# A two-pass decoder layer on eight cores: gate and w_o tiles as seven block products in fp16, and the mixer in another order

**Profiler page.** One profiled execution on the slowest core, in us unless ns is written; L12 is line 12 of the kernel. 1 busy time (PEld: TensorE's weight loads), 2 busy tenths in 40 slices (PEclk: granted clock), 3 DMA queues, 4 the chain that ended last, 5 costly groups with the idle time before them and its releaser, 6 DMA issues.

```text
span 3077.0 us, 41184 instructions; the slowest of 8 cores (3026.2 to 3077.0 us)
## 1 busy us (share of the span) xinstructions
PE 2944.9 (96%) x14114; PEld 1380.8 (45%) x14244; DVE 1467.7 (48%) x2154; ACT 1021.4 (33%) x1791; POOL 124.5 (4%) x239
## 2 busy tenths in 40 slices
PE   5999999999798999999999999999999999699997
PEld 2445544444344544444444444444444444244446
DVE  6414122744663122533676545333336677565647
ACT  2212244133332343034665555555411112111133
POOL 0000000000000000000000000000000000000000
PEclk9789999999899999999999999999999999899998
DMA  7546766667885656434998676666756675995674
GB/s 167 100 71 91 119 104 131 147 141 176 188 193 93 113 96 151 83 79 87 206 214 177 126 177 143 127 134 132 172 96 133 137 164 110 182 203 106 138 153 164
DMA packets 187162, 424.99 MB, mean 138 GB/s; under 512 B 19408, under 2 KB 113872, under 8 KB 157008
## 3 DMA queue, kind: packets, MB, share of 16 engines
q0 software_dynamic: 33840, 245.91, 47.6%
q1 hardware_dynamic: 116256, 142.89, 15.6%
q10 hardware_dynamic: 36864, 33.57, 3.2%
HBM read 588.47 MB, written 71.30 MB: 214 GB/s over the span
## 4 chain that ended last, share of the span: by engine, by line
PE 86%; DMA 6%; DVE 3%; issue 2%; SPq 2%; ACT 1%; DVEq 0%; ACTq 0%; POOL 0%; POOLq 0%
PE pb L525 42%; PE pb L329 35%; PE pb L606 3%; PE pb L534 2%; PE pb L378 2%; DMA out<-rowH 2%; DMA rowH<-h_keep 1%; DMA slot<-w_in 1%; SPq L1587 1%; DMA rowX<-x 1%; PE pb L341 1%; DMA f<-x 1%; DVE pt L943 1%; DMA pB<-pBp 0%; PE pb L356 0%
## 5 line engine op out<-in xcount | busy, mean ns | idle before, releaser
L329 PE MATMUL pb<-u,slot 128*128 128x512 bf16 x4311 | 978.4, 387 | 14.9 <-ACT gsa L678 7.5
L329 PEld LDWEIGHTS pb<-u,slot 128*128 128x128 bf16 x4416 | 437.6, 99 | 547.2 <-issue 93.6
L525 PE MATMUL pb<-rawH,wslot 128*128 128x512 f16 x1952 | 445.6, 381 | 3.2 <-ACT qp L819 3.1
L819 ACT ACTIVATE qp<-pb 128x512 f32<-128x512 f32 x342 | 202.8, 593 | 670.7 <-PE pb L525 657.9
L525 PE MATMUL pb<-rawU,wslot 128*128 128x512 f16 x1696 | 384.2, 379 | 0.1
L943 DVE TENSOR_TENSOR qp<-qp,pb 128x512 f32<-128x512 f32 x192 | 131.9, 687 | 385.7 <-ACT qp L819 239.6
L525 PEld LDWEIGHTS pb<-rawH,wslot 128*128 128x128 f16 x1952 | 191.7, 98 | 238.4 <-issue 12.9
L525 PEld LDWEIGHTS pb<-rawU,wslot 128*128 128x128 f16 x1696 | 165.8, 98 | 200.4 <-issue 0.5
L829 ACT ACTIVATE qp<-qp 128x512 f32<-128x512 f32 x192 | 121.0, 630 | 209.2 <-DVE qp L943 181.7
L525 PE MATMUL pb<-S4a,wslot 128*128 128x512 f16 x656 | 162.6, 393 | 27.2 <-DVE f L943 27.2
L525 PE MATMUL pb<-S2a,wslot 128*128 128x512 f16 x656 | 155.9, 381 | 6.1 <-ACT qp L819 4.4
(11 more groups left out here) (173 smaller groups left out, 2803.9 us busy)
## 6 DMA issues: line engine op xcount, KB each, us to landing
wslot<-w_up POOLq DMA_DIRECT2D x64, 1024.0 KB, 9.1
slot<-w_in POOLq DMA_DIRECT2D x56, 1024.0 KB, 12.3
wslot<-w_dn POOLq DMA_DIRECT2D x56, 1024.0 KB, 9.4
hid_keep<-st ACTq DMA_DIRECT2D x256, 128.0 KB, 6.0
slot<-w_cv POOLq DMA_DIRECT2D x18, 1024.0 KB, 10.0
slot<-w_o POOLq DMA_DIRECT2D x16, 1024.0 KB, 8.6
rowX<-x SPq DMA_DIRECT2D x64, 256.0 KB, 8.3
h_keep<-f SPq DMA_DIRECT2D x16, 1024.0 KB, 12.9
```

The source lines that it names most:

```text
L329: inst = e.matmul(bk, lhsT=w[:, k * n + c0:k * n + c0 + 128], rhs=rhs(k), start=(k == 0), stop=(k == nk - 1))
L525: inst = e.matmul(bk, lhsT=wslots[n % 3][:, blk, k, :], rhs=rhs[:, k, :], start=(start and k == 0), stop=(k == 7), skip_group_check=not start)
L819: e.activation(out=qp[at % 6], in_=banks[3 * (n % 2) + src], func=AF.Copy).then_inc(act_done, T.up("act", "r%d" % (i + 1), n))
```

**Old kernel.**

| | before |
|---|---|
| time, median of 3 runs | 3059.31 us (3057.57 to 3059.96) |
| profiled execution, slowest core, span | 3077.0 us (no other time is recorded for that execution) |
| spans of the eight cores | 3026.2 to 3077.0 us |
| busy: TensorE / VectorE / ScalarE | 96% / 48% / 33% |
| TensorE matmuls, weight loads | 14114, 14244 |
| mean granted clock, core 6 | 0.973 |
| share of the chain of waits: TensorE | 86% |

**Reference program.**

```python
u = rms_norm(h, g_pre_mix)
z_pool, v_conv, g_conv, gate_a, gate_b = split(u @ w_in)      # 1024, 1024, 1024, 2048, 2048 columns
y_a = causal_multiscale_pool(z_pool, w_pool_grp, scale) @ w_pool_out
y_b = conformer_conv(v_conv, g_conv, ...) @ w_conv_out        # GLU, 31 taps, LayerNorm, silu
m = sigmoid(gate_a) * y_a + sigmoid(gate_b) * y_b
h = h + rms_norm(m @ w_o, g_post_mix)
u = rms_norm(h, g_pre_mlp)
f = square(relu(u @ w_up)) @ w_down
h = h + rms_norm(f, g_post_mlp)
# h: 16 meta tokens + 2048 tokens, 2048 channels; d_ff 8192; one layer
```

**Patch.** For each of the 16 gate tiles of a pass, for w_o's tiles 1 to 7 in pass 0 and 1 to 6 in pass 1, the four output blocks (2 halves x 2 output blocks, 16 inner blocks) are made from seven products of 8 matmuls instead of eight. The operands are sums and differences of the quarters of u (or m), made once per pass by VectorE, and of the weight tile, made by VectorE in every tile (`m_sums`, `m_last`). ScalarE copies the accumulating bank three times (r1, r2, r3), and VectorE adds a copy to another bank (`m_combine`). These tiles lie in slots of 12 KB, three of them; the 16 tiles ahead of the gates in slots of 9216 bytes, four of them. The data of u, m and w_in, w_o are fp16 instead of bf16. The convolution of channel groups 0 to 3 moves ahead of the gates. All ga tiles come before the pooled projection, and the gb tiles lie among the tiles of both projections; each gate multiplies its projection in place. The row buffers of x are split into four (`rowN`, next u) and five (`rowX`, residual) instead of six for both.

```diff
-    GATES = [(kind, t) for t in range(8) for kind in ("ga", "gb")]
-    FRONT = [[("v", 0), ("g", 0), ("z", 0), ("v", 1), ("g", 1), ("z", 1), ("v", 2), ("g", 2), ("v", 3), ("g", 3),
-              ("z", 2), ("z", 3)] + GATES,
-             [(kind, t) for t in range(4) for kind in ("v", "g")] + [("z", t) for t in range(4)] + GATES]
+    FRONT = [[("v", 0), ("g", 0), ("z", 0), ("v", 1), ("g", 1), ("v", 2), ("g", 2), ("v", 3), ("g", 3), ("z", 1),
+              ("cv", 0), ("cv", 1), ("z", 2), ("cv", 2), ("cv", 3), ("z", 3)],
+             [(kind, t) for t in range(4) for kind in ("v", "g")]
+             + [("z", 0), ("z", 1), ("cv", 0), ("cv", 1), ("z", 2), ("cv", 2), ("cv", 3), ("z", 3)]]
+    MIX = [("ga", 0), ("cv", 4), ("ga", 1), ("cv", 5), ("ga", 2), ("cv", 6), ("ga", 3), ("cv", 7), ("ga", 4), ("ga", 5),
+           ("ga", 6), ("ga", 7), ("po", 0), ("gb", 0), ("po", 1), ("gb", 1), ("po", 2), ("po", 3), ("co", 0), ("gb", 2),
+           ("gb", 3), ("co", 1), ("gb", 4), ("gb", 5), ("co", 2), ("gb", 6), ("gb", 7), ("co", 3)]
+    WO = [("wo", t) for t in range(8)]
+    def operands(kind, s):
+        if kind == "u":
+            a = [u_of[s][:, h, 8 * b:8 * b + 8, :] for h in range(2) for b in range(2)]
+            return a + [su[0], su[1], a[2], su[2]]
+        a = [M[s][:, 8 * b:8 * b + 8, h, :] for h in range(2) for b in range(2)]
+        return a + [sm[0], sm[1], a[2] if s == 0 else sm[3], sm[2]]
...
+            for n, (kind, t) in enumerate(FRONT[s] + MIX + WO):
+            off = 9216 * (n % 4) if n < 16 else 12288 * ((n - 16) % 3)
...
+            def m_product(q, name, bk, start, rhs, blk):
+                w = tile6[tile_no[q]]
+                for k in range(8):
+                    inst = e.matmul(bk, lhsT=w[:, blk, k, :], rhs=rhs[:, k, :], start=(start and k == 0), stop=(k == 7),
+                                    skip_group_check=not start)
+                inst.then_inc(mm_done, T.up("mm", name, *q))
+            def m_head(q, a):
+                arrive(*q)
+                set_of[q] = 3 * side[0]
+                m_product(q, "P1", take(set_of[q], ("C21",) + q, "act"), True, a[0], 0)
+            def m_body(q, a, key):
+                b = set_of[q]
+                m_product(q, "P2", take(b + 1, ("C11",) + q, "dve"), True, a[1], 2)
+                e.wait_ge(act_done, T.at("act", "r1", *q))
+                e.wait_ge(dve_done, T.at("dve", "T2", *q))
+                e.wait_ge(dve_done, T.at("dve", "S", key, q[1], 1, 1))
+                m_product(q, "P6", banks[b], False, a[5], 5)
+                m_product(q, "P5", take(b + 2, ("C12",) + q, "dve"), True, a[4], 4)
+                e.wait_ge(act_done, T.at("act", "r2", *q))
+                e.wait_ge(dve_done, T.at("dve", "S", key, q[1], 3, 1))
+                e.wait_ge(dve_done, T.at("dve", "T3", *q))
+                m_product(q, "P7", banks[b], False, a[6], 1)
+            def m_tail(q, a, key):
+                b = set_of[q]
+                e.wait_ge(act_done, T.at("act", "r3", *q))
+                e.wait_ge(dve_done, T.at("dve", "T4", *q))
+                m_product(q, "P4", banks[b], False, a[3], 2)
+                e.wait_ge(dve_done, T.at("dve", "C22", *q))
+                e.wait_ge(dve_done, T.at("dve", "S", key, q[1], 2, 1))
+                m_product(q, "P3", banks[b + 2], False, a[7], 3)
+                leave(*q)
...
+            def m_sums(q):
+                e.tensor_tensor(out=w[:, 4, :, :], in0=w[:, 1, :, :], in1=w[:, 0, :, :], op=ALU.subtract)
+                e.tensor_tensor(out=w[:, 5, :, :], in0=w[:, 3, :, :], in1=w[:, 4, :, :], op=ALU.subtract)
+                e.tensor_tensor(out=w[:, 1, :, :], in0=w[:, 3, :, :], in1=w[:, 1, :, :], op=ALU.subtract)
+            def m_last(q):
+                e.wait_ge(mm_done, T.at("mm", "P2", *q))
+                e.tensor_tensor(out=w[:, 2, :, :], in0=w[:, 2, :, :], in1=w[:, 5, :, :], op=ALU.subtract)
+            def m_combine(q, name):
+                r, mm = {"C11": ("r1", "P2"), "C22": ("r3", "P5"), "C12": ("r2", "P3")}[name]
+                e.wait_ge(act_done, T.at("act", r, *q))
+                e.wait_ge(mm_done, T.at("mm", mm, *q))
+                part = m_part(q, name)
+                add(part, part, bank_of(*(("C11",) if name == "C11" else ("C12",)), *q), name, *q)
...
+                def pool_gate(j, h):
+                    at = M[s][:, j, h, :]
+                    e.tensor_tensor(out=at, in0=bank_of("ya", s, h, j), in1=at, op=ALU.mult)
+                def conv_gate(j, h):
+                    bk = bank_of("yb", s, h, j)
+                    e.tensor_tensor(out=bk, in0=bk, in1=gs[j // 2 % 2][:, j % 2, h, :], op=ALU.mult)
+                def conv_add(j, h):
+                    at = M[s][:, j, h, :]
+                    add(at, bank_of("yb", s, h, j), at, "m", s, h, j)
...
# VectorE, start of pass 1 (behind the residual chain and the u2 work)
-            for j in range(8):
-                pool(j)
-            for n in range(16):
+            pool(0)
+            pool(1)
+            for j in range(2):
+                pool(2 + j)
+                for n in (2 * j, 2 * j + 1):
+                    sum_c(n)
+                    sum_q(n)
+            pool(4)
+            pool(5)
+            for which in range(3):
+                m_asum("u", 1, which, 0)
+                m_asum("u", 1, which, 1)
+            for n in range(4, 8):
                 sum_c(n)
                 sum_q(n)
...
+            e.wait_ge(mm_done, T.at("mm", "z", 1, 7, 1))
+            m_asum("u", 1, 3, 0)
+            m_asum("u", 1, 3, 1)
+            m_sums(("ga", 1, 0))
+            mixer(1, steps)
```

More of the change, by code:

```diff
@@ L200, in build_program, with quartered @@
+    def quartered(kind, t, s):
+        return kind in ("ga", "gb") or kind == "wo" and 0 < t < (8 if s == 0 else 7)
     tiles, tile_no = [], {}
     for s in range(NPASS):
-        n_gate = 0
-        for kind, t in FRONT[s]:
-            tile_no[kind, s, t] = len(tiles)
[L205 to L221, removed]
+        for n, (kind, t) in enumerate(FRONT[s] + MIX + WO):
+            off = 9216 * (n % 4) if n < 16 else 12288 * ((n - 16) % 3)
+            size = 9216 if kind == "cv" else 8192
+            room_of = 12288 if quartered(kind, t, s) else size
+            over = max([i for i, old in enumerate(tiles) if old[0] < off + room_of and off < old[0] + old[2]], default=None)
+            tile_no[kind, s, t] = len(tiles)
+            bf = kind in ("cv", "po", "co") or s == 0 and (kind, t) in RAW
+            src = w_in_d[IN_AT[kind] + t] if kind in IN_AT else SRC[kind][t]
+            tiles.append((off, size, room_of, over, BF16 if bf else FP16, src))
@@ new lines, in build_program, with blocks @@
+    whole = [sb(R0 + t[0], [128, (t[2] if t[2] == 12288 else t[1]) // 2], t[4], f"tile{i}") for i, t in enumerate(tiles)]
+    tile_at = [w[:, 0:t[1] // 2] for w, t in zip(whole, tiles)]
+    tile6 = {i: whole[i].rearrange("p (b k c) -> p b k c", b=6, k=8) for i, t in enumerate(tiles) if t[2] == 12288}
+    last_over = [max(i for i, old in enumerate(tiles) if old[0] < 12288 * (n + 1) and 12288 * n < old[0] + old[2])
+                 for n in range(3)]
+    def blocks(i):
+        return tile_at[i].rearrange("p (b k c) -> p b k c", b=4, k=8)
@@ L314, in next_bank, with arrive, leave, group @@
                 return take(i, step, by)
[L316 to L325, removed]
+            def arrive(kind, s, t):
+                i = tile_no[kind, s, t]
+                e.wait_ge(tile_in[i % 4], 16 * (i // 4 + 1))
+                return tile_at[i]
+            def leave(kind, s, t):
+                T.value[("mm", "tile", tile_no[kind, s, t])] = T.now["mm"]
+            def group(step, bk, w, n, c0, nk, rhs, pace=None):
                 for k in range(nk):
@@ L330, in group, with group16 @@
                                     stop=(k == nk - 1))
+                inst.then_inc(mm_done, T.up("mm", *step))
+            def group16(step, bk, w, oc, rhs, pace=None):
+                for k in range(16):
+                    if pace is not None:
+                        pace(k)
+                    inst = e.matmul(bk, lhsT=w[:, oc + (0 if k < 8 else 2), k % 8, :], rhs=rhs(k), start=(k == 0),
+                                    stop=(k == 15))
                 inst.then_inc(mm_done, T.up("mm", *step))
@@ L382, in pool_maps, with in_group, side_bank, convolve @@
-            def pool_maps(s, g):
+            def in_group(kind, s, t, oc, h, w):
+                step = (kind, s, 2 * t + oc, h)
+                group16(step, next_bank(step, "act"), w, oc, lambda k: u_of[s][:, h, k, :], u_pace(s, h))
+            side = [0, 0]
+            def side_bank(step, by):
+                i = 3 * (1 - side[0]) + side[1] % 3
+                side[1] += 1
+                return take(i, step, by)
+            def convolve(s, j, i, bk):
+                w = arrive("cv", s, j)
+                for b in range(2):
+                    g = 4 * j + 2 * i + b
+                    for m in range(9):
```

(172 more changed lines are left out.)

638 lines of the change are left out of this document (374 added, 264 removed).

**Outcome.** The kernel now needs 2.2% more time.

| | before | changed |
|---|---|---|
| time, median | 3059.31 us (5 runs) | 3123.22 us (5 runs) |
| ratio to before | | 1.0225, 95% interval 1.0172 to 1.0278 |
| spans of the eight cores, profiled execution | 3026.2 to 3077.0 us | 3071.8 to 3106.3 us |
| first product of the MLP, median of eight cores | 1403.5 us | 1437.9 us |
| of this, TensorE busy / idle, medians | 1350.4 / 55.7 us | 1280.0 / 159.1 us |

The kernel became slower by 2.3%, where 1.8% faster was forecast. Idle here is the length of the stretch less TensorE's busy time in it. From the first product of the MLP to the end both profiled cores take the same, 1659 us before and 1657 us after, so all of it happened ahead of the MLP.

A forecast was written before the change was run, and what follows sets the result against it. The prediction took TensorE to bound the kernel between 250 and 1418 us. It summed 3059 - 79 (matmuls) + 26 (new waits) = 3006 us and predicted 3004 us, between 2982 and 3035.

The forecast's parts named there:

- The matmuls: Gate tiles and 13 of 16 w_o tiles: 360 matmuls fall away at 0.219 us each, 79 us saved.
- The waits that come with it: All added waits, at the seams, tile loads and VectorE running late: 26 us in the sum.
- The step: In each seven-product tile, 4.5 us of added VectorE work mostly hides in 12.3 us of matmuls, but not at seams.
- The wait before the first gate tile of pass 1: TensorE before 950 us: six pools, twelve partial sums and eight operand sums come first; 7.5 us grows by 7 us.
- The wait for hacc: TensorE's wait of 17.6 us stays or grows by about 3 us, with five row ring buffers for six.
- The loads of gate and convolution tiles: Pairs take 16.3 us instead of 17.8, three slots for four, against 17.4 us for one load: about 5 us.
- The seams of w_o: Two starts of the w_o products and the norm after the last tile: about 2 us each, 6 in all.
- The alternative named in the prediction: Each of 45 tiles waits 2 us, 90 us return, time 3096 us; slower was given 0.03.

**Why the prediction was wrong.**

The kernel was forecast to gain 1.8% and lost 2.3%.

**The matmuls: right.** 360 matmuls fewer at 0.216 us are 78 us, against 79 in the sum. In w_o this is seen almost whole: pass 0's tiles take 99.5 us instead of 110.5, where 56 matmuls less are 12.1. That the data are fp16 instead of bf16 costs nothing here: a plain tile of 64 matmuls takes 13.98 us in both kernels.

**The waits that come with it: the step that failed.** The sum had 26 us for all new waits; TensorE's idle time ahead of the MLP rose from 55.7 to 159.1 us, 103 us. The step said that a gate tile's 4.5 us of VectorE work hides in 12.3 us of products. As an amount that was fair (a weight sum took 0.69 us, not 0.6; VectorE is 55% busy in all). But a tile of seven products depends on more than an amount. In each one TensorE waits four times for an answer of ScalarE or VectorE, and both engines work in the order of their queues. A plain tile asks nothing of them but free banks, and work like a pool with four partial sums (10 us), a LayerNorm block (4.9 us) or the x statistics hid behind it. In the changed kernel such work stands in front of an addition, a copy or a gate multiplication that TensorE needs.

**The main cause, shown:** the seven products in the gate tiles. With the gate tiles alone put back to 64 plain matmuls the kernel took 3091 us (ratio 1.0084 instead of 1.0225): it does 55 us more of matmuls and has 61 us less idle time. So in the gates the seven products gave back all that they saved.

**Place in the queues, shown for a part:** with only the LayerNorm steps moved between the gate multiplications the six waits of 3.0 us at the pooled tiles went on all eight cores, 18 us. With the additions for the statistics of x put in pairs between the steps of their tiles some 6 us more went. That is 24 of the 61 us, without one operation fewer. With both moves and the convolution of pass 0 one z tile later the ratio fell to 1.0056. For the rest of the 61 us no run separates place from amount of work; the rows show the same picture there, as at the second gate tile, where a pool and four partial sums stood ahead of an addition and TensorE waited 2.29 us.

**The new order, the smaller cause:** with plain gates 42 us more idle time than before were left. The convolution tiles of pass 0 now come before SyncE has issued the 32 + 16 small transfers of their input and its halo, which takes it 54 us: TensorE waits 15 us. In the trace before, the same 48 issues ended at 246 us, and the first convolution came at 262. The prediction didn't mention this. With that convolution one z tile later the halo wait went on six of eight cores.

The wait before the first gate tile of pass 1 was forecast to grow by 7 us from 7.5. On the profiled cores it grew to 23.4 us, by 16, but the kernel before is uneven here: six cores waited 5.4 to 7.9 us, and the two that ran from 93 to 233 us at a granted clock of 1.00 instead of 0.81, as all cores do after, 14.8 and 17.3 us. After, all eight waited 21.1 to 25.4 us. Against those two cores it grew by 8 us, so the 7 may be near for an even start. The mechanism was in part another one: the convolution's evictions in front need sums that stand behind the pools, and the pools wait for the transfers of u for pass 1 (`u_keep`), 21 to 26 us after and 5 to 12 us before. In variants with the same order these transfers landed earlier on some cores, and the stretch then waited 11 to 15 us instead of 26 to 31. Why they land late is open. With the convolution of pass 1 moved behind the z tiles they landed earlier on all eight cores, and the stretch still waited 11 to 22 us. The first gate tile also stands behind 14 partial sums and not the 12 of the prediction. The sum for the norm of x (8.5 us) was also not in it.

**Smaller terms.** The wait for hacc, the sums for the norm of h, stayed, as forecast: 18.4 against 17.6 us on the profiled cores, 6 to 18 us over the cores in both kernels. The loads of gate and convolution tiles, 5 us in the sum, made no wait on the changed kernel's profiled core and 0.7 to 4.6 us on five others: three slots were nearly enough. The seams of w_o were put at 6 us; the norm behind the last tile cost 1.6 us, and the first product of the MLP now waits 8.0 us for operand sums and the norm's sums in VectorE's queue.

**The clock.** Before, six of the eight cores ran from 93 to 233 us at a granted clock of 0.81 and cores 2 and 3 at 1.00; after, all eight ran at 1.00 up to the first new wait. Cores 2 and 3 before are the fair measure: MLP at 1390.5 us, TensorE busy 1330.5 and idle 60 us. From there, 78 us less matmuls and 99 us more idle time leave 27 us of the 48 by which the changed kernel's 1437.9 is later; TensorE's busy time is 1280, which is 27 us above 1330.5 - 78. Most of this goes to matmuls at a lower granted clock behind the new waits (0.93 in the stretch of 240 to 340 us, 0.92 in that of 500 to 650, where before had 1.00). Summed over windows of 10 us, the busy time times what the granted clock lacked to 1.00 is 12.5 us on cores 2 and 3 before and 37 us after (median of the cores). So in this pair the new waits cost on average about a quarter of their length once more.

The alternative named in the prediction, that each of the 45 tiles waits 2 us for a copy, a combination or a weight sum and the kernel takes 3096 us, was the right kind and the wrong places: the 32 gate tiles lost it, at a few seams with pools, LayerNorm and statistics, and the 13 w_o tiles with little else in the queues lost almost nothing.

**What to carry to other kernels.**

A scheme that trades matmuls for small answers from other engines can be paid in queue positions, which busy shares don't show. Before you cost it, write down for each such answer what stands ahead of it in its engine's queue at that time, how long that takes, and whether any of it waits for the tile itself; use it first where those queues hold nothing else, as w_o here. Where it has to run beside other work, break that work into pieces short enough that TensorE doesn't run out of free banks meanwhile (here one operation of 1.2 us between two gate multiplications) and put none of it behind the addition that needs the last product.

**What the runs showed that had not been expected.**

- SyncE took 40.5 us to issue 32 transfers of 32 KB and 13.5 us for 16 of 2 KB, so 1.27 and 0.84 us each. A consumer that moves forward must look at the issue time, not only at landing (medians of 5.2 and 2.8 us in the changed kernel):

```profile
152.81 40.53 SPq L1984 DMA_DIRECT2D aa<-av  x32
193.38 13.47 SPq L2045 DMA_DIRECT2D aa<-halom  x16
```

- The early stretch at a granted clock of 0.81, between the two levels of 1.2 and 2.4 GHz, comes and goes by cores: six of eight in the profile before, none in the changed kernel's, four of eight with plain gates, two with the LayerNorm steps spread. It costs about 20 us on a core that has it, so the place of a stage should be compared between cores of the same kind. A tile of 64 matmuls of the kernel before took 16.96 us in it, 13.97 outside:

```profile
145.95 16.96 PE L329 MATMUL pb<-u,slot 128*128 128x512 bf16 x62
...
233.79 13.97 PE L329 MATMUL pb<-u,slot 128*128 128x512 bf16 x62
```

The Trainium skill ("TensorE: Matmul & The Clock Gate", Seeing it yourself) tells of a limiter that takes a whole die to 13/16 of the clock, 0.81, once a third core of the die runs dense matmuls, and holds it while the load lasts. The level agrees with these rows. The rest does not: cores 0 and 1 were at 0.81 while cores 2 and 3 of the same die were at 1.00, and the stretch ended at 233 us with the load unchanged; the measurement decides.
